# Post-norms: the root and the scaled chunk kept in PSUM instead of SBUF

### What is the reference?

```python
def rms_norm(x, g):
    xf = x.astype(jnp.float32)
    y = xf * lax.rsqrt(jnp.mean(xf * xf, axis=-1, keepdims=True) + EPS)
    return (y * g.astype(jnp.float32)).astype(x.dtype)
...
        h = h + rms_norm(m, norm_gains[layer, 1])
        a = rms_norm(h, norm_gains[layer, 2])
        h = h + rms_norm(sq_relu_mlp(a, mlp_w1[layer], mlp_w2[layer]), norm_gains[layer, 3])
```

### What was edited?

The root of a post-norm is written over the bank that held its sum (aux[0]), and the scaled chunk goes to the one bank aux[3], instead of the SBUF tile rstd and the two SBUF tiles tmp. As there is one tile for the scaled chunk and not two, the scaling of chunk c waits for the addition of chunk c-1 and not of chunk c-2.

```diff
@@ -739,18 +739,22 @@
                 self.norm = LastDirect(DC, total, load=load)
                 self.scaled, self.added = shared("post_scaled", DC), shared("post_added", DC)
                 self.gain_at = gain_at
+                self.rstd, self.scaled_in = aux[0][:], aux[3][:]
+
+            def root(self, act):
+                self.norm.root(act, to=self.rstd)
 
             def dve(self, dve, then=None):
 
                 dve.wait_ge(*self.norm.ready())
                 for c in range(DC + 1):
                     if c < DC:
-                        if c >= 2:
-                            dve.wait_ge(*self.added.at(c - 2))
-                        dve.scalar_tensor_tensor(tmp[c % 2], tile(acc, c), gain("norm", self.gain_at + c), rstd,
+                        if c:
+                            dve.wait_ge(*self.added.at(c - 1))
+                        dve.scalar_tensor_tensor(self.scaled_in, tile(acc, c), gain("norm", self.gain_at + c), self.rstd,
                                                  ALU.mult, ALU.mult).then_inc(self.scaled.sem, 1)
                         dve.wait_ge(*self.scaled.at(c))
-                        dve.tensor_tensor(tile(hT, c), tile(hT, c), tmp[c % 2], ALU.add).then_inc(self.added.sem, 1)
+                        dve.tensor_tensor(tile(hT, c), tile(hT, c), self.scaled_in, ALU.add).then_inc(self.added.sem, 1)
                     if c >= 1 and then:
                         then.rest(dve, c - 1)
 
@@ -933,7 +937,7 @@
                 for c in range(DC):
                     emptied(act, self.st, DC + c, self.st.turns - 1)
                     self.post.norm.square(act, tile(acc, c), c)
-                self.post.norm.root(act)
+                self.post.root(act)
 
             def dve(self, dve, then=None):
                 self.pre.adds(dve)
```

### What did one profiled run look like?

How to read it: one execution, slowest core, us unless ns; L and a number is a source line. 1 busy time by engine, 2 the same in 40 slices (tenths; PEclk the granted TensorE clock), 3 DMA queues, 4 the chain that set the end, 5 groups by cost and what they waited for, 6 DMA issues and landing times.

```text
span 2611.0 us, 32618 instructions
## 1 busy us (share of the span) xinstructions
PE 2570.2 (98%) x11891; PEld 2094.9 (80%) x11891; DVE 1104.6 (42%) x1894; ACT 652.2 (25%) x1091; POOL 1940.6 (74%) x1669
## 2 busy tenths in 40 slices
PE   7999999999999999999999999999999999999999
PEld 6778888887888788888777888888877877888887
DVE  7544222127767422112586452525442332643433
ACT  3433111014444311101356221203011021411111
POOL 6456988886665598888581888887967866988784
PEclk9999999999999999999999999999999999999999
DMA  5122322332221233332210333332212222334231
GB/s 154 52 77 65 113 97 96 96 97 73 72 65 65 65 97 97 97 96 88 73 62 20 88 98 96 98 97 89 97 65 96 81 66 78 98 97 113 81 109 69
DMA packets 284869, 224.27 MB, mean 86 GB/s; under 512 B 13555, under 2 KB 274652, under 8 KB 284636
## 3 DMA queue, kind: packets, MB, share of 16 engines
q1 hardware_dynamic: 284188, 222.44, 27.8%
q10 hardware_dynamic: 576, 0.40, 0.1%
HBM read 220.72 MB, written 2.10 MB: 85 GB/s over the span
## 4 chain that ended last, share of the span: by engine, by line
PE 89%; DVE 7%; issue 1%; DVEq 1%; ACT 1%; DMA 0%; POOL 0%; SPq 0%; ACTq 0%
PE proj L626 25%; PE proj L628 25%; PE proj L627 25%; PE aux L2272 1%; PE proj L2236 1%; PE proj L2235 1%; PE proj L2237 1%; DVE top L1801 1%; DVEq L1804 1%; PE aux L2063 1%; PE aux L2249 1%; DVE hT L753 1%; PE proj L809 1%; DVE F L750 1%; DVE a_lo L715 1%
## 5 line engine op out<-in xcount | busy, mean ns | idle before, releaser
L626 PE MATMUL proj<-a_hi,w_hi 128*128 128x512 f32 x1864 | 744.6, 399 | 0.0
L628 PE MATMUL proj<-a_hi,w_lo 128*128 128x512 f32 x1864 | 726.8, 390 | 0.0
L627 PE MATMUL proj<-a_lo,w_hi 128*128 128x512 f32 x1864 | 726.6, 390 | 0.0
L1298 POOL TENSOR_TENSOR w_hi<-raw,small 128x512 fp32r<-128x512 f32 x375 | 394.7, 1053 | 418.3 <-PE proj L628 327.9
L1305 POOL TENSOR_TENSOR w_hi<-raw,small 128x512 fp32r<-128x512 f32 (+2 forms) x443 | 481.8, 1088 | 182.9 <-PE proj L628 180.4
L1310 POOL TENSOR_TENSOR w_lo<-raw,w_hi 128x512 fp32r<-128x512 f32 (+2 forms) x443 | 589.3, 1330 | 5.4
L1309 POOL TENSOR_TENSOR w_lo<-raw,w_hi 128x512 fp32r<-128x512 f32 x374 | 487.9, 1305 | 29.3
L626 PE MATMUL proj<-g_hi,w_hi 128*128 128x512 f32 x1184 | 464.0, 392 | 1.1 <-DVE g_lo L613 0.6
L628 PE MATMUL proj<-g_hi,w_lo 128*128 128x512 f32 x1184 | 461.1, 389 | 0.0
L627 PE MATMUL proj<-g_lo,w_hi 128*128 128x512 f32 x1184 | 461.1, 389 | 0.0
L626 PEld LDWEIGHTS proj<-a_hi,w_hi 128*128 128x128 f32 x1864 | 350.7, 188 | 78.4 <-issue 5.3
(11 more groups left out here) (307 smaller groups left out, 2542.7 us busy)
## 6 DMA issues: line engine op xcount, KB each, us to landing
raw<-in_mlp_w SPq DMA_DIRECT2D x64, 1024.0 KB, 5.3
raw<-in_f_w_up SPq DMA_DIRECT2D x88, 512.0 KB, 5.0
raw<-in_b_w_in SPq DMA_DIRECT2D x24, 1024.0 KB, 5.2
raw<-in_hgrn_w_in SPq DMA_DIRECT2D x32, 512.0 KB, 4.9
raw<-in_f_w_down SPq DMA_DIRECT2D x16, 1024.0 KB, 5.2
raw<-in_b_w_out SPq DMA_DIRECT2D x8, 1024.0 KB, 5.1
raw<-in_f_w_down SPq DMA_DIRECT2D x8, 768.0 KB, 4.3
raw<-in_a_w_in SPq DMA_DIRECT2D x5, 1024.0 KB, 5.3
```

Source lines behind the costliest of these rows:

```text
L626: pe.matmul(psum[r][:], w_hi[r][:, w], xh, start=k == 0, stop=False)
L627: pe.matmul(psum[r][:], w_hi[r][:, w], xl, start=False, stop=False)
L628: last = pe.matmul(psum[r][:], w_lo[r][:, w], xh, start=False, stop=k == kc - 1)
L1298: first = pool.tensor_tensor(hi[:, 0:n], src[:, 0:n], nothing.to_broadcast([P, n, P]), ALU.subtract)
```

### How long did it take before?

| what | value |
|---|---|
| median of three runs | 2613.92 us |
| the profiled execution's own time | 2612.78 us |
| its span | 2611.0 us |
| busy: PE, DVE, ACT, POOL | 98%, 42%, 25%, 74% of the span |
| chain that ended last: PE, DVE, ACT | 89%, 7%, 1% |
| L750, 32 instructions: mean, median, longest | 823, 744, 1775 ns |
| L753, 32 instructions: mean, median (min), longest | 774, 691, 1643 ns |
| the four post-norms, start of the first L750 | 232.17, 589.81, 891.76, 1254.02 us |
| first and last group of L656, second post-norm | 593.72 and 608.00 us |
| the same, third post-norm | 899.49 and 915.53 us |
| granted clock, 586 to 610 and 888 to 918 us | 1.00 and 0.94 of full speed |
| L1639, scaling from SBUF with a root in aux into aux, mean | 753 ns |

### What was predicted before the run?

TensorE was taken to bound the kernel nearly everywhere, waiting for VectorE at the four post-norms. Gross 5.3 us less a 2.4 us charge made 2.9 us saved: 2611.0 us, range 2608.0 to 2613.2.

### Faster or slower?

The edit hardly moved the run time (-0.29%).

The change made the kernel faster: 2605.85 us (seven runs, 2603.1 to 2607.95) against 2612.88 us for the kernel before (seven runs, 2611.85 to 2614.14), a ratio of 0.9971 with a 95% interval of 0.9962 to 0.998. Repeated with fresh runs of both it was 2605.29 against 2612.22 us, 0.9973 (0.9962 to 0.9984).

The account below looks back on a forecast made before the run.

Parts of the forecast that it names:

- Main cause of the gain: First and third post-norm: all-SBUF VectorE operations collide with POOL, stretching 0.75 and 0.69 us to 1.43 and 1.64; PSUM operands remove this.
- The gross gain: First post-norm 0.95 us, third 4.3 us saved after about 1 us stays for a_lo's all-SBUF operation; gross 5.3 us.
- the charge for results in PSUM: Each post-norm: some 0.09 us more per chunk, second scaling 0.2 us once; roughly 0.6 us each, 2.4 us in all.
- The way to the other side: All four post-norms: PSUM results 0.2 us late per chunk, collisions move to a_lo; lose 5, win 3, 2616 us; slower 0.04.

### Why was the prediction wrong, and where it was right?

The kernel gained 7.0 us, from 2612.88 to 2605.85, where 1.9 to 2.9 us had been forecast, depending on which median of before is taken. The direction was right, the size was not.

**Main cause of the gain: right.** The prediction held that the two VectorE operations of a post-norm (the scaling of a chunk and its addition to the residual), all in SBUF, collide with GpSimd, and that one operand in PSUM ends this. With the root and the scaled chunk in SBUF, VectorE's scaling and addition each read two tensors from SBUF, and such an operation and one of GpSimd, which splits weights from SBUF, held each other up. This is the main cause of the 7.0 us: 5.5 of them come from the two of the four post-norms in which the two engines met, 0.89 from the first and 4.61 from the third. In the third, the first two scalings and additions took 1.43, 1.64, 1.52 and 1.41 us instead of 0.75 and 0.69, TensorE waited 2.00 us for a_lo (the low part of the new activations, which VectorE makes next), and then had a mean granted clock of 0.51, about the lower level of 1.2 GHz, for some 3.4 us. With one of the two inputs in PSUM all 64 operations keep 0.76 us or less. It was shown from both sides. With the root alone in PSUM only additions were stretched (up to 1132 ns) and the kernel took 2608.63 us. With the scaled chunk alone only scalings were (up to 1782 ns), although they write to PSUM then, and the kernel took 2608.39 us; so the inputs decide and not the place of the result. And with all operands in SBUF but GpSimd held back in the third post-norm, they fell to 0.74 and 0.69 us as soon as GpSimd stood still, and the kernel took 2609.86 us against 2612.3. The Trainium skill, page "SBUF — State Buffer", section "SBUF: two separate sides", states such an exclusive lock on a port pair that both engines share, held for a whole instruction, for a VectorE operation with two SBUF inputs against a GpSimd operation that reads SBUF. The traces agree: both partners were stretched, GpSimd's operation to 1.72 us where it takes 1.27 alone.

**The gross gain: right, a little small.** Predicted were 0.95 us in the first post-norm and 4.3 in the third, measured 0.89 and 4.61. The prediction had a_lo's operation, whose tensors all stay in SBUF, keep about 1 us of the collision; one takes 1.52 us instead of 0.74, and TensorE waits 0.37 us for it. (The prediction's own terms for the third add up to 1.63 + 2.00 + 1.76 - 1 = 4.39 us, and it went on with 4.3.)

**The step that failed: the charge for results in PSUM.** The prediction took 2.4 us off, 0.6 for each post-norm, as six dependent additions through PSUM start 0.11 us over their duration apart. In the changed kernel the addition follows its scaling by 0.78 to 0.79 us, as in SBUF, the period of VectorE stays at 2.05 us, and the two undisturbed post-norms lost about 0.1 us each instead of 0.6. The second scaling does start later for its new wait, by 0.12 us where 0.2 was charged. The row that gave the price was of another form: those additions (L530) wait for two semaphores, and the second wait is an instruction of its own, 21 ns long, that stands behind the earlier operation's end. Giving the changed kernel's additions a second wait, on a semaphore reached long before, moved them from 0.78 to 0.86 us behind the scaling and the kernel from 2605.85 to 2609.31 us; part of that is that more of a_lo's work then met GpSimd in the third post-norm, where TensorE waited 1.20 us for it instead of 0.37. So a separate wait costs 0.07 to 0.08 us on a dependent chain, and the result in PSUM nothing that these rows show. Without the charge the forecast would have been 2613.92 - 5.3 = 2608.6 us.

**What else lies between forecast and result.** The forecast of 2611.0 us is 5.15 us above the measured 2605.85. The charge makes 2.4 of them, and the gross gain, 5.3 instead of 5.5, makes 0.2. Another 1.0 is the starting point: it was the median of three runs, 2613.92 us, where seven runs give 2612.88. That leaves 1.5 us, which no step of the prediction had.

**These 1.5 us.** Between the second and the third post-norm, around 856 us, the profiled kernel before ran some microseconds at a lower clock (mean 0.57 in 4 us) on the same matmuls that the changed kernel ran at 1.00. The kernel before with GpSimd held back only later, the same program up to there, showed no such stretch, so it is not bound to the code. It was absent in both traces of the changed kernel and present in both of the kernel before, and both timed comparisons gave about 7 us and not 5.5. The post-norms account for 5.5; the rest is this clock in the traces (1.5 us in one pair of traces, 2.8 in the other). Why the medians, too, differ by 1.5 us more than the post-norms give stays open.

**The way to the other side** (results in PSUM 0.2 us late per chunk and the collisions moved to a_lo, 2616 us) did not come: neither the lateness was there, nor more than 0.37 us of waiting for a_lo.

### What carries over to other kernels?

Where an elementwise operation of VectorE with two SBUF tensors runs beside a busy GpSimd on the critical path, put one of the two in a free PSUM bank, and look for durations that jump (0.69 to 1.64 us) in an otherwise constant line, and for GpSimd's own line stretched beside them. One input in PSUM is enough for an operation, but each half of this change alone left the other operation exposed. It has to be an input: a scaling with its result in PSUM and both inputs in SBUF still took up to 1.78 us. Before taking the price of a dependency from another line of the profile, see how many semaphores that line waits for: one more wait is one more instruction, 0.07 to 0.08 us here.

### What was not expected of the hardware?

A wait of 2.00 us by TensorE was followed by some 3.4 us at half clock, in both traces of the kernel before, so the four stretched operations ahead of the first a_lo, 0.7 to 1.0 us each, are not all that this place lost. In the six other traces, where no single wait for a_lo there was over 0.80 us, the clock stayed at 1.00 in this post-norm. And TensorE's clock fell around 853 to 860 us in three of eight traces on the same matmuls, worth 1.5, 2.8 and 2.9 us. In all eight it fell again in places between 1260 and 1420 us (mean 0.96 to 0.98), and the time from the fourth post-norm to the end ranged from 1354.1 to 1357.1 us without regard to the change. Many changes bring no more than that: profile differences of that size want a second trace of each kernel.
